# Causal mask as a product on TensorE, carry copy on GpSimd, and 1 - sigmoid kept in the scores' PSUM bank

**Profile.** One profiled execution on the slowest core, in us unless ns is written; L12 is line 12 of the kernel. 1 busy time (PEld: TensorE's weight loads), 2 busy tenths in 40 slices (PEclk: granted clock), 3 DMA queues, 4 the chain that ended last, 5 costly groups with the idle time before them and its releaser, 6 DMA issues. The chain is left out here.

```text
span 896.4 us, 13511 instructions; the slowest of 8 cores (874.1 to 896.4 us)
## 1 busy us (share of the span) xinstructions
PE 771.5 (86%) x5456; PEld 718.9 (80%) x5456; DVE 490.1 (55%) x702; ACT 318.9 (36%) x513; POOL 286.4 (32%) x225
## 2 busy tenths in 40 slices
PE   1688779889999989999999899878788888888985
PEld 1457569889999889988998898777788787777875
DVE  5776544133424320134001696378898998897477
ACT  3314424221212121212113322435576565664442
POOL 0342203110102120112005755243666564867021
PEclk9989798999999999999999989899999999999998
DMA  8765463674522010010104445837554565632581
GB/s 268 220 193 158 103 174 63 165 218 158 161 95 83 1 59 1 15 46 1 59 1 137 124 112 149 232 95 198 156 140 134 149 163 145 153 105 69 174 250 47
DMA packets 52845, 111.52 MB, mean 124 GB/s; under 512 B 4912, under 2 KB 26416, under 8 KB 51760
## 3 DMA queue, kind: packets, MB, share of 16 engines
q1 hardware_dynamic: 38960, 90.74, 35.9%
q10 hardware_dynamic: 13824, 19.93, 7.6%
HBM read 89.68 MB, written 18.87 MB: 121 GB/s over the span
## 5 line engine op out<-in xcount | busy, mean ns | idle before, releaser
L76 POOL TENSOR_TENSOR w_lo<-w_raw,w_hi 128x1024 fp32r<-128x1024 f32 x38 | 99.7, 2623 | 248.5 <-ACT w_hi L70 248.4
L84 PE MATMUL a_acc<-w_hi,a_hp_hi 128*128 128x256 f32 x448 | 129.6, 289 | 2.3 <-DVE a_ev L594 2.3
L84 PE MATMUL a_acc<-w_hi,a_hp_lo 128*128 128x256 f32 x448 | 127.5, 285 | 0.0
L84 PE MATMUL a_acc<-w_lo,a_hp_hi 128*128 128x256 f32 x448 | 127.5, 285 | 0.0
L70 ACT ACTIVATE w_hi<-w_raw 128x1024 fp32r<-128x1024 f32 x86 | 90.0, 1058 | 98.7 <-DMA w_raw<-in_w_all 82.3
L1758 POOL TENSOR_TENSOR c_hit<-c_hit,c_left 128x512 f32<-128x512 f32 (+1 forms) x64 | 85.3, 1338 | 76.5 <-DVE c_left L1627 76.5
L84 PE MATMUL a_acc<-a_hp_hi,w_hi 128*128 128x512 f32 (+1 forms) x256 | 102.0, 398 | 5.9 <-POOL a_hp_lo L705 5.9
L84 PE MATMUL a_acc<-a_hp_lo,w_hi 128*128 128x512 f32 (+1 forms) x256 | 97.2, 380 | 0.0
L84 PE MATMUL a_acc<-a_hp_hi,w_lo 128*128 128x512 f32 (+1 forms) x256 | 97.0, 379 | 0.0
L76 DVE TENSOR_TENSOR w_lo<-w_raw,w_hi 128x1024 fp32r<-128x1024 f32 x48 | 72.3, 1505 | 35.0 <-ACT w_hi L70 34.7
L84 PEld LDWEIGHTS a_acc<-w_hi,a_hp_hi 128*128 128x128 f32 x448 | 85.6, 191 | 2.5 <-DVE a_ev L594 2.5
(11 more groups left out here) (241 smaller groups left out, 1840.5 us busy)
## 6 DMA issues: line engine op xcount, KB each, us to landing
w_raw<-in_w_all SPq DMA_DIRECT2D x86, 512.0 KB, 5.0
a_arena<-in_x SPq DMA_DIRECT2D x16, 512.0 KB, 7.9
values<-a_ev ACTq DMA_DIRECT2D x32, 256.0 KB, 2.3
keys<-a_ev ACTq DMA_DIRECT2D x24, 256.0 KB, 4.3
a_ev<-in_w_mod SPq DMA_DIRECT2D x11, 512.0 KB, 7.5
a_arena<-in_w_mod SPq DMA_DIRECT2D x8, 512.0 KB, 5.2
k_hl<-keys SPq DMA_DIRECT2D x8, 512.0 KB, 8.6
c_k_hl<-keys SPq DMA_DIRECT2D x8, 512.0 KB, 8.5
```

Of the source, the lines that this page charges most:

```text
L76: return engine.tensor_tensor(w["lo"][unit % 2][:, cols], w["raw"][place][:], w["hi"][unit % 2][:, cols].bitcast(F32), ALU.subtract)
L84: mm = nc.tensor.matmul(out, a, b, start=start and n == 0, stop=stop and n == 2)
```

**Old kernel.**

| | before |
|---|---|
| median of 3 runs | 895.28 us (890.13 to 898.11) |
| profiled execution: span of its slowest core | 896.4 us |
| spans of the 8 cores | 874.1 to 896.4 us |
| TensorE busy | 771.5 us (86%) |
| VectorE busy | 490.1 us (55%) |
| ScalarE busy | 318.9 us (36%) |
| GpSimd busy | 286.4 us (32%) |

**Reference program.**

```python
for blk in range(S // SB_BLOCK):
    t0 = blk * SB_BLOCK
    t1 = t0 + SB_BLOCK
    z = jnp.einsum('bthd,bshd->bhts', qf[:, t0:t1], kf[:, :t1]) * scale
    mask = jnp.arange(t1)[None, :] < (t0 + jnp.arange(SB_BLOCK))[:, None]
    log_1m_beta = jnp.where(mask, -jax.nn.softplus(z), 0.0)
    log_surv = lax.cumsum(log_1m_beta, axis=3, reverse=True) - log_1m_beta
    a = jnp.where(mask, jnp.exp(jax.nn.log_sigmoid(z) + log_surv), 0.0)
    outs.append(jnp.einsum('bhts,bshd->bthd', a, vf[:, :t1]))
...
y_a = (o_a * jax.nn.silu(z_a.astype(jnp.float32))).astype(dt)
...
merged = (jax.nn.sigmoid(g_a) * (y_a @ w_branch[l, 0])
          + jax.nn.sigmoid(g_b) * (y_b @ w_branch[l, 1])
          + jax.nn.sigmoid(g_c) * (y_c.astype(dt) @ w_branch[l, 2]))
y = (merged @ w_out[l]).astype(jnp.float32)
```

**Change tried.** For the diagonal blocks a third product adds a matrix to the scores in PSUM that is -2^100 where the key is not earlier than the query and 0 elsewhere, so both sigmoids come out masked; the two masks on VectorE go. The carry (the last value of the scan two units before, copied to the spare column that GpSimd reads) is copied by GpSimd, and the scan takes its start from the older tile itself. Sigmoid(-z) is written over z in its PSUM bank, after sigmoid(z), and the scan reads it there; its second operand, which the operation bypasses, is now hit. The scores of unit u therefore wait for the scan of unit u - 2 where they waited for its sigmoids. The memset of left covers two columns where it covered the whole tile.

```diff
+FAR = -2.0 ** 100
+def carries(u):
+    return sum(ATT[m][1] < NKC - 1 for m in range(u + 1))
...
-                after(pe, sig_done, u - 1)
-                for q, first in ((q_hl, True), (q_lh, False)):
-                    mm = nc.tensor.matmul(z_ps[u % 2][:, 0:width], q[:, hd, b * P:(b + 1) * P],
-                                          k_hl[hd % 2][:, j * KC:j * KC + width], start=first, stop=not first)
-                mm.then_inc(z_done, 1)
+                after(pe, scanned, u - 1)
+                z, keys = z_ps[u % 2], k_hl[hd % 2][:, j * KC:j * KC + width]
+                nc.tensor.matmul(z[:, 0:width], q_hl[:, hd, b * P:(b + 1) * P], keys, start=True, stop=False)
+                if j == NKC - 1:
+                    if u == 0:
+                        pe.wait_ge(later_made, 3)
+                    nc.tensor.matmul(z[:, width - P:width], ident_r[:], later[:], start=False, stop=False)
+                nc.tensor.matmul(z[:, 0:width], q_lh[:, hd, b * P:(b + 1) * P], keys, start=False, stop=True).then_inc(z_done, 1)
...
                 act.wait_ge(z_done, u + 1)
-                after(act, scanned, u - 1)
-                nc.scalar.activation(miss[u % 2][:, 0:width], z_ps[u % 2][:, 0:width], ACT.Sigmoid, scale=-SCALE)
                 after(act, turned, u - HITS + 1)
-                nc.scalar.activation(hit[u % HITS][:, 0:width], z_ps[u % 2][:, 0:width], ACT.Sigmoid, scale=SCALE).then_inc(sig_done, 1)
+                nc.scalar.activation(hit[u % HITS][:, 0:width], z_ps[u % 2][:, 0:width], ACT.Sigmoid, scale=SCALE)
+                nc.scalar.activation(z_ps[u % 2][:, 0:width], z_ps[u % 2][:, 0:width], ACT.Sigmoid, scale=-SCALE).then_inc(sig_done, 1)
...
-            nc.vector.memset(left_mem[:], 1.0).then_inc(set_up, 1)
+            for col in (KC - P, KC):
+                nc.vector.memset(left_mem[:, :, col:col + 1], 1.0).then_inc(set_up, 1)
...
-                to, m = left[u % LEFTS], miss[u % 2]
-                if j == NKC - 1:
-                    dve.wait_ge(sig_done, u + 1)
-                    last = slice(width - P, width)
-                    nc.vector.tensor_tensor(m[:, last], m[:, last], skip[:], ALU.max).then_inc(masked, 1)
-                    nc.vector.tensor_tensor(hit[u % HITS][:, last], hit[u % HITS][:, last], keep[:], ALU.mult).then_inc(masked, 1)
-                    dve.wait_ge(masked, 2 * (diagonals.index(u) + 1))
-                    after(dve, a_done, u - LEFTS + 1)
+                to, miss = left[u % LEFTS], z_ps[u % 2]
+                if u == 0:
+                    dve.wait_ge(set_up, 2)
+                after(dve, a_done, u - LEFTS + 1)
+                after(dve, carried, carries(u - QBLK))
+                if ATT[u][1] == NKC - 1:
                     start = 1.0
                 else:
-                    after(dve, a_done, u - LEFTS + 1)
                     dve.wait_ge(scanned, u - QBLK + 1)
-                    nc.vector.tensor_copy(to[:, KC:KC + 1], left[(u - QBLK) % LEFTS][:, 0:1]).then_inc(carried, 1)
-                    dve.wait_ge(sig_done, u + 1)
-                    dve.wait_ge(carried, inner.index(u) + 1)
-                    start = to[:, KC:KC + 1]
-                back = m[:, 0:width][:, ::-1]
-                nc.vector.tensor_tensor_scan(to[:, 0:width][:, ::-1], back, back, start, ALU.mult, ALU.bypass).then_inc(scanned, 1)
+                    start = left[(u - QBLK) % LEFTS][:, 0:1]
+                dve.wait_ge(sig_done, u + 1)
+                nc.vector.tensor_tensor_scan(to[:, 0:width][:, ::-1], miss[:, 0:width][:, ::-1], hit[u % HITS][:, 0:width][:, ::-1], start,
+                                             ALU.mult, ALU.bypass).then_inc(scanned, 1)
...
-            for tile, fill in ((keep, 0.0), (skip, 1.0)):
-                nc.gpsimd.affine_select(out=tile[:], in_=tile[:], compare_op=ALU.is_gt, fill=fill, base=0,
-                                        pattern=[[-1, P]], channel_multiplier=1).then_inc(masks_made, 1)
+            nc.gpsimd.affine_select(out=later[:], in_=later[:].bitcast(F32), compare_op=ALU.is_gt, fill=FAR, base=0,
+                                    pattern=[[-1, P]], channel_multiplier=1).then_inc(later_made, 1)
 
             def weights(u):
-                width = keys_of(u)
+                width, to = keys_of(u), left[u % LEFTS]
+                if ATT[u][1] < NKC - 1:
+                    pool.wait_ge(scanned, u - QBLK + 1)
+                    if u == QBLK:
+                        pool.wait_ge(set_up, 2)
+                    nc.gpsimd.tensor_copy(to[:, KC:KC + 1], left[(u - QBLK) % LEFTS][:, 0:1]).then_inc(carried, 1)
+                    pool.wait_ge(carried, carries(u))
                 pool.wait_ge(scanned, u + 1)
...
```

More of the change, by code:

```diff
@@ L1269, in attention_and_output @@
         q_hl, q_lh = g["q_hl"], g["q_lh"]
-        miss_mem, hit_mem, left_mem = sb("miss", [P, 2, KC]), sb("hit", [P, HITS, KC]), sb("left", [P, LEFTS, KC + 1])
-        miss, hit, left = ([mem[:, i, :] for i in range(n)] for mem, n in ((miss_mem, 2), (hit_mem, HITS), (left_mem, LEFTS)))
-        gam = miss_mem[:].rearrange("p a b -> p (a b)")
+        gam_mem, hit_mem, left_mem = sb("gam", [P, D]), sb("hit", [P, HITS, KC]), sb("left", [P, LEFTS, KC + 1])
+        hit, left = ([mem[:, i, :] for i in range(n)] for mem, n in ((hit_mem, HITS), (left_mem, LEFTS)))
+        gam = gam_mem[:]
         bet = hit_mem[:].rearrange("p a b -> p (a b)")[:, 0:D]
@@ L1283, in attention_and_output @@
         tmp = [sb(f"tmp{i}", [P, 2, OWN]) for i in range(2)]
-        keep, skip, fold = sb("keep", [P, P]), sb("skip", [P, P]), sb("fold", [P, 2, P])
+        later, ident_r, fold = sb("later", [P, P], F32R), sb("ident_r", [P, P], F32R), sb("fold", [P, 2, P])
         stats, mv, small = sb("stats", [P, QBLK, 4, 6]), sb("mv", [P, QBLK, 2]), sb("small", [P, 3, QBLK])
@@ L1297, in attention_and_output @@
         spare_loaded = [s_(f"spare_loaded{i}") for i in range(2)]
-        set_up, masks_made, fold_made = s_("set_up"), s_("masks_made"), s_("fold_made")
-        z_done, sig_done, masked, carried, scanned = s_("z_done"), s_("sig_done"), s_("masked"), s_("carried"), s_("scanned")
+        set_up, later_made, fold_made = s_("set_up"), s_("later_made"), s_("fold_made")
+        z_done, sig_done, carried, scanned = s_("z_done"), s_("sig_done"), s_("carried"), s_("scanned")
         a_done, turned, hi_done, lo_done = s_("a_done"), s_("turned"), s_("hi_done"), s_("lo_done")
@@ L1594, in _ @@
         def _(dve):
-            diagonals = [u for u in range(NA) if ATT[u][1] == NKC - 1]
-            inner = [u for u in range(NA) if u not in diagonals]
-            nc.vector.memset(left_mem[:], 1.0).then_inc(set_up, 1)
+            for col in (KC - P, KC):
+                nc.vector.memset(left_mem[:, :, col:col + 1], 1.0).then_inc(set_up, 1)
             nc.vector.memset(fold[:], 0.0).then_inc(fold_made, 1)
@@ L1602, in _ @@
             nc.vector.memset(stats[:], 0.0).then_inc(fold_made, 1)
-            dve.wait_ge(set_up, 1)
-            dve.wait_ge(masks_made, 4)
             def scan(u):
-                _, j, b = ATT[u]
                 width = keys_of(u)
-                to, m = left[u % LEFTS], miss[u % 2]
-                if j == NKC - 1:
-                    dve.wait_ge(sig_done, u + 1)
-                    last = slice(width - P, width)
-                    nc.vector.tensor_tensor(m[:, last], m[:, last], skip[:], ALU.max).then_inc(masked, 1)
-                    nc.vector.tensor_tensor(hit[u % HITS][:, last], hit[u % HITS][:, last], keep[:], ALU.mult).then_inc(masked, 1)
-                    dve.wait_ge(masked, 2 * (diagonals.index(u) + 1))
-                    after(dve, a_done, u - LEFTS + 1)
+                to, miss = left[u % LEFTS], z_ps[u % 2]
[4 more added lines that the diff above has]
+                if ATT[u][1] == NKC - 1:
                     start = 1.0
                 else:
-                    after(dve, a_done, u - LEFTS + 1)
                     dve.wait_ge(scanned, u - QBLK + 1)
-                    nc.vector.tensor_copy(to[:, KC:KC + 1], left[(u - QBLK) % LEFTS][:, 0:1]).then_inc(carried, 1)
-                    dve.wait_ge(sig_done, u + 1)
-                    dve.wait_ge(carried, inner.index(u) + 1)
-                    start = to[:, KC:KC + 1]
-                back = m[:, 0:width][:, ::-1]
-                nc.vector.tensor_tensor_scan(to[:, 0:width][:, ::-1], back, back, start, ALU.mult, ALU.bypass).then_inc(scanned, 1)
+                    start = left[(u - QBLK) % LEFTS][:, 0:1]
+                dve.wait_ge(sig_done, u + 1)
+                nc.vector.tensor_tensor_scan(to[:, 0:width][:, ::-1], miss[:, 0:width][:, ::-1], hit[u % HITS][:, 0:width][:, ::-1], start,
+                                             ALU.mult, ALU.bypass).then_inc(scanned, 1)
             def low(u):
@@ L1744, in _ @@
         def _(pool):
-            nc.gpsimd.memset(keep[:], 1.0).then_inc(masks_made, 1)
-            nc.gpsimd.memset(skip[:], 0.0).then_inc(masks_made, 1)
```

(15 more changed lines are left out.)

**Effect.** Run time went down by 5.0%.

| | before | after |
|---|---|---|
| median | 898.11 us (5 runs, 890.13 to 923.34) | 852.23 us (5 runs, 845.11 to 886.29) |
| ratio to before | 1 | 0.950, 95% interval 0.943 to 0.957 |
| profiled execution: span of its slowest core | 896.4 us | 847.7 us |
| first to last scan, mean of the 8 cores | 207.0 us | 170.1 us |
| first scan begins at, mean of the 8 cores | 603.5 us | 590.6 us |

The kernel became 5.0% faster, 46 us in the medians, over twice the 20 us that were forecast. The time from the first scan to the last, the start of each read from the trace for every core of the profiled execution, fell by 36.9 us, 34 to 39 us on every core.

What follows compares the result with a forecast made beforehand. VectorE was taken to set the attention stage's pace, with TensorE next, capping the gain at 18 us: 895 - 18 = 877, and 875 us with a little more from the scans; range 858 to 893.

Steps and rivals of the forecast that it cites:

- VectorE sets the pace of the attention stage: Attention stage, about 610 to 822 us: VectorE fullest, 28.1 us busy of 30; TensorE waits 21.5 us for its low part.
- 35.4 us of VectorE's work are removed (two masks and a copy): VectorE in the attention stage loses masks over hit, 15.4 us, over miss, 13.3 us, and 48 carry copies, 6.7 us.
- The scans might shorten by 17 us; half of it is counted: VectorE's 48 scans, if always 1292 ns from PSUM, save 17 us; half counted, some 44 us less on VectorE altogether.
- GpSimd has room, and nothing of its own changes: GpSimd in the attention stage, 18.4 us busy of 30, has room for 48 added copies of one column.
- TensorE's busy time is a floor of 187 us, 5 more for the added products, so the stage stops at 194 us: Attention stage: TensorE busy 187 of 212 us, under 5 us added; at share 0.98 about 194 us, 18 less.
- The strongest way to the slower side: TensorE stalls for the score bank, scans for the carry copy: Attention stage: 0.5 us lost in each of 64 slots gives 909 us; chance of slower by over 1% 0.10.
- Outside the stage nothing changes: Rest of the kernel, outside the attention stage: only 1 us of memset changes.

**Why it came out at 852 us and not at 875.**

The main cause: the scan no longer reads both of its operands from SBUF. While it did, a scan and a GpSimd instruction that met excluded each other, and VectorE, which set the pace of the attention stage, lost the time. "The stage" is the time from the first scan to the last, a mean of the 8 cores: 207.0 us before, 170.1 us after. With the place of sigmoid(-z), and the waits and order that go with it, as the only part of the change, it took 175.0 us; with the other parts kept and sigmoid(-z) back in SBUF it took 196.0 us, and the kernel 0.985 of before. With sigmoid(-z) in SBUF and only the scan's unused second operand in PSUM it was back at 170.2 us. The Trainium skill, page "SBUF — State Buffer", section "Who interferes with whom", has this as a rule: a VectorE instruction with two SBUF inputs contends with a GpSimd instruction that reads SBUF, one with at most one SBUF input (outside the two-port modes) does not. The runs agree: before, each of the 240 scans (8 cores) that began with more than 0.3 us of a GpSimd instruction to go took that rest plus 1.08 to 1.09 us; after, 145 such scans took 1.27 to 1.29 us each.

Of the 46 us in the medians the stage gave 37, where 18 were forecast; the rest came ahead of it (12.9 us in the profiled pair, of which the change's part is not shown), where 1 us of memset was forecast. Step by step:

- **VectorE sets the pace of the attention stage.** Right. TensorE's waits for VectorE's low part fell from 21.5 to 0.9 us, and the stage with them.
- **35.4 us of VectorE's work are removed (two masks and a copy).** The number is what the rows say, but it was no work for the larger part. The mask over miss took 831 ns in the mean in SBUF and 290 ns with an operand in PSUM, for the same 128 columns. With both masks put back on VectorE and sigmoid(-z) left in PSUM, they cost 14.8 us and not 28.7 us, and the stage lost 4 us.
- **The scans might shorten by 17 us; half of it is counted.** They shortened by all of it: 61.5 us in place of 78.7, every carried scan 1.27 to 1.29 us. The prediction saw the steady low part beside the unsteady scan, and one PSUM operand as the difference between them, but did not look at what GpSimd was doing during the long scans. A timeline of the two engines would have shown that it is not chance: without GpSimd's work in it no scan was long.
- **GpSimd has room, and nothing of its own changes.** Missed: the exclusion worked both ways. Its product of 512 columns went from a mean of 1403 to 1203 ns, and TensorE's wait for it ahead of the transposes from 9.0 to 0.9 us.
- **TensorE's busy time is a floor of 187 us, 5 more for the added products, so the stage stops at 194 us.** This is the step that failed and cost most of the error, because it capped the gain at 18 us. The share was forecast rightly (0.98, and it is 0.98 over the stage), the amount of work was not: TensorE was busy 167.6 us in the changed stage and not 192. First, one of the fuller stretches of 30 us was taken for all of 212 us, at 0.88; between the first and the last scan it was 173.1 of 205.5 us, 0.84. Second, busy time of products is not fixed work. In an unbroken run of 256-column products each is shown as 0.28 us while the next starts 0.12 us later, so every gap adds the tail of the last one. With fewer gaps the busy time fell by 5.4 us, although 16 products were added.

The whole stage on the slowest core, before and after (start:end, length; busy us (count) of TensorE's products, its weight loads, VectorE, ScalarE, GpSimd; clock, DMA):

```profile
614.84:820.33 205.49, 173.06 (x1267) 160.33 (x1266) 186.53 (x229) 129.30 (x233) 130.51 (x83) 0.98 0.54 143
```

```profile
597.88:768.61 170.73, 167.63 (x1281) 160.66 (x1282) 139.03 (x151) 129.88 (x234) 124.46 (x130) 0.99 0.68 173
```

The rows that show the tail, TensorE in the kernel before:

```profile
670.18 0.39 PE L1442 MATMUL c_o<-c_aT_hi,c_v_hl 128*128 128x256 f32 x1 [0.91 <-DVE c_aT_lo L1633]
670.40 0.28 PE L1442 MATMUL c_o<-c_aT_lo,c_v_hl 128*128 128x256 f32 x1
670.52 0.28 PE L1442 MATMUL c_o<-c_aT_hi,c_v_hl 128*128 128x256 f32 x1
```

TensorE's weight loads would have given a better ceiling. Their busy time hardly depends on the gaps: 160.3 us of the stage before, 160.7 us after. At a share of 0.94 to 0.95, which only the changed kernel shows, 160.3 us make a stage of 169 to 171 us; 170.7 us were measured on this core. The Trainium skill, page "Perfetto Trace Analysis", section "Identifying the Most-Contended Engine", gives this rule: matmul busy share is a poor measure of TensorE's headroom, the busy share of the weight loads a better one. The trace agrees. With the scan cut to half of its columns, 33 us less on VectorE, the stage shrank by only 3 us more, to 167.1, and TensorE was busy without a gap: after the change it is TensorE that limits the stage.

- **The clock, at which the prediction put nothing.** Before, every core ran short stretches of the stage at TensorE's lower level, 1.2 GHz, and its mean granted clock there was 0.959 to 0.992; after, it was 1.00 on seven cores and 0.99 on one. In the 13 us ahead of one such stretch TensorE was busy 8.6 us and waited 3.8 us at once for the low part. The cores with 0.959 had stages of 208.5 to 209.1 us, the one with 0.992 had 204.1 us; carried on to 1.00, an estimate from the eight cores, it would be some 203 us. So about 4 of the stage's 37 us are clock; that it rose because TensorE's waits went is likely and was not tested. It does not stand in for the exclusion: with sigmoid(-z) back in SBUF the clock in the stage was 0.991, and the stage took 196.0 us.
- **The strongest way to the slower side: TensorE stalls for the score bank, scans for the carry copy.** Neither happened. On the slowest core TensorE waited 2.0 us in all for a scan before the scores, and a scan 0.2 us for the copy. In every second slot the bank's scan is sure to be over, since TensorE has just waited for a low part that VectorE makes after it; in the others it was over in time but for that one wait.
- **Outside the stage nothing changes.** The program there is the same, and yet in the profiled pair the first scan starts 12.9 us earlier in the mean of the cores. The cause lies before the change acts. The same 20 us of the kernel before and of the changed kernel, slowest core of each:

```profile
120.00:140.00 20.00, 14.42 (x57) 11.30 (x56) 11.14 (x24) 6.50 (x10) 1.43 (x3) 0.83 0.37 101
```

```profile
120.00:140.00 20.00, 18.63 (x102) 15.33 (x101) 13.92 (x29) 8.69 (x15) 4.19 (x10) 1.00 0.33 108
```

Here the core of before got 57 products done and the other 102. Two cores of before (0 and 5) had no such loss and began their scans at 591 and 590 us, where the changed kernel's cores began at 585 to 598. The loss is not tied to the kernel before: in the run with the halved scan, which has the whole change in it, two cores began their scans at 609 and 612 us and the other six at 584 to 594. On the two other chips the kernel before had medians of 885 us, not 898. So some 37 us of the 46 are shown to be the change's, in the stage itself; what makes a core slower in its first 200 us stays open, and no run was made on it.

**What to carry to other kernels.**

When an instruction of VectorE shows a mean well above its shortest time, put GpSimd's timeline beside it before pricing it: in this kernel two operands in SBUF made the two engines exclude each other, and moving either operand, even one that the operation ignores, to PSUM freed both. A cost read from such a row is partly waiting and does not go where the instruction goes. To find how far a stage can shrink until TensorE stops it, take the weight loads over the whole stage, not the busy time of the products in one full stretch of it.

**What the runs showed of the hardware.**

- A scan of 512 columns takes 1.28 us with a start from a tile and 1.22 us with a constant one, whether its operands lie both in SBUF or one in PSUM, as long as GpSimd keeps out. With one operand in PSUM, 256 columns with a start from a tile take 0.75 us.
- The exclusion is not a sharing: a scan with both operands in SBUF that began 0.03 us behind a weight split of 2.40 us on GpSimd took 3.45 us, the rest of the split and 1.08 us. The reverse shows in one-column copies on GpSimd, whose mean was 0.84 us with sigmoid(-z) in SBUF and the scan's both operands there, and 0.33 us in the changed kernel. In the changed kernel 41 of the 48 took under 0.25 us, and the 7 that took 1.18 to 1.19 us all began while VectorE was at a weight split, whose two operands still lie in SBUF.
- ScalarE can overwrite a PSUM bank in place at the price of writing elsewhere: sigmoid(-z) took 604 ns over its own bank (changed kernel) and 598 ns into SBUF (kernel before), means of 56 with 512 columns.
